# Input projection: four column tiles, instead of two, projected while the tokens are normalized

## The diff under test

Four column tiles are projected while the tokens are normalized, with up to two pieces after a tile's transposes. Each of the 24 pieces is stored by itself, from six places in `u_out`; `x_in`, `x_norm`, `h_full` now lie in one allocation, whose end is later the second row of results and whose start holds the residual pass's buffers, so that this pass starts after the last tile's transposes. The first two weight tiles are split by ScalarE ahead of the first tile of tokens, the next two after tiles 1 and 2. VectorE's order is written out as a loop over the tiles. The core of the diff (declarations, SyncE's final waits and the arguments that carry the slot left out):

```diff
+AHEAD_COLS = 4
 def projections_ahead():
     n = 0
     for t in range(N_TILES):
-        ahead = [n] if n < 2 * CHUNKS and last_tile_of(n // 2) < t else []
+        ahead = [i for i in range(n, min(n + 2, AHEAD_COLS * CHUNKS)) if last_tile_of(i // AHEAD_COLS) < t]
         n += len(ahead)
         yield t, ahead
-    yield None, range(n, 2 * CHUNKS)
+    yield None, range(n, AHEAD_COLS * CHUNKS)
...
+        early = m.sbuf("early", [P, 4 * D_MODEL + L])
+        x_in = early[:, :2 * D_MODEL].rearrange("p (s d) -> p s d", s=2)
+        x_norm = early[:, 2 * D_MODEL:4 * D_MODEL].rearrange("p (s d) -> p s d", s=2)
+        h_full = early[:, 4 * D_MODEL:6 * D_MODEL].rearrange("p (s k n) -> p s k n", s=2, k=KD)
+        res_x, res_gain = x_in[:, 0, :], x_norm
...
+        w_hi = m.sbuf("w_hi", [P, AHEAD_COLS, KD, P], F32R)
+        w_lo = m.sbuf("w_lo", [P, AHEAD_COLS, KD, P], F32R)
+        u_out = m.sbuf("u_out", [P, L])
+        u_rows = [u_out[:], early[:, 4 * D_MODEL:]]
...
@@ SyncE @@
-                load_x(2, 0)
-                with sp.Fori(0, (N_TILES - 3) // 2) as i:
-                    load_x(3 + 2 * i, 1)
-                    load_x(4 + 2 * i, 0)
+                waiting = []
+                for t, ahead in projections_ahead():
+                    if t is not None and t + 2 < N_TILES:
+                        load_x(t + 2, t % 2)
+                    if t in (0, 1):
+                        load_w(t + 2, t)
+                    for n in waiting:
+                        store_piece(n)
+                    waiting = ahead
                 for s in range(2):
-                    load_w(s + 2, s)
-                    store_u(s, s)
-                with sp.Fori(1, IN_TILES // 2 - 1) as i:
+                    load_w(AHEAD_COLS + s, s)
+                for n in waiting:
+                    store_piece(n)
+                with sp.Fori(AHEAD_COLS // 2, IN_TILES // 2 - 1) as i:
...
@@ GpSimd @@
+                pool.wait_ge(normed, N_TILES)
+                pool.wait_ge(transposed, N_TILES)
                 for row, v in enumerate((dram["ln0_g"], dram["ln0_b"])):
...
@@ ScalarE @@
+                def evacuate_piece(n):
                     act.wait_ge(proj_done, n + 1)
+                    if n >= CHUNKS:
+
+                        act.wait_ge(piece_stored[n % CHUNKS], 16 * (n // CHUNKS))
+                    act.activation(piece_place(n), proj[:, n % 4, :CHUNK], ACT.Copy).then_inc(evacuated, 1)
...
+                for j in range(2):
+                    weight_hi(j, j, 0)
                 act.wait_ge(gains_loaded, 16)
                 for t, ahead in projections_ahead():
                     if t is not None:
                         gains(t, t % 2, free=(t >= 2))
                         split_hi(t, t % 2)
                     if t in (1, 2):
-                        weight_hi(t - 1, t - 1, 0, free=False)
+                        weight_hi(t + 1, t - 1, 1)
                     for n in ahead:
-                        evacuate_chunk(n, n % 4, n % 2, n // 2)
-                weight_hi(2, 0, 1)
+                        evacuate_piece(n)
+                first_round, last_round = AHEAD_COLS // 2, IN_TILES // 2 - 1
+                weight_hi(AHEAD_COLS, 0, first_round)
+                weight_hi(AHEAD_COLS + 1, 1, first_round)
...
@@ VectorE @@
                 normalize(0, 0, free=False)
                 normalize(1, 1, free=False)
+                weight_lo(0, 0)
                 tile_stats(2, 0, 1)
...
                 weight_lo(1, 1)
...
+                for t in range(N_TILES):
+                    split_lo(t, t % 2)
+                    if t + 2 < N_TILES:
+                        normalize(t + 2, t % 2)
+                    if t in (1, 2):
+                        weight_lo(t + 1, t - 1)
+                    if t + 3 < N_TILES:
+                        tile_stats(t + 3, (t + 3) % 2, (t + 3) // 2)
...
@@ TensorE @@
                     if t is not None:
                         transposes(t, t % 2, free=(t >= 2))
                     for n in ahead:
-                        if n < 2:
+                        if n < AHEAD_COLS:
                             pe.wait_ge(w_lo_made, n + 1)
 
-                        pe.wait_ge(lo_made, last_tile_of(n // 2) + 1)
-                        project_chunk(n, n % 4, n % 2, n // 2)
-                with pe.Fori(1, IN_TILES // 2) as i:
+                        pe.wait_ge(lo_made, last_tile_of(n // AHEAD_COLS) + 1)
+                        project_chunk(n, n % 4, n % AHEAD_COLS, n // AHEAD_COLS)
+                with pe.Fori(AHEAD_COLS // 2, IN_TILES // 2) as i:
```

More of the change, by code:

```diff
@@ L121, in input_projection @@
         m = Memory(nc, stack, "inp")
-        x_in = m.sbuf("x_in", [P, 2, D_MODEL])
-        x_norm = m.sbuf("x_norm", [P, 2, D_MODEL])
+        early = m.sbuf("early", [P, 4 * D_MODEL + L])
[3 more added lines that the diff above has]
+        res_x, res_gain = x_in[:, 0, :], x_norm
         stats = m.sbuf("stats", [P, 2, 12])
         ln = m.sbuf("ln", [P, 2, 4])
-        h_full = m.sbuf("h_full", [P, 2, KD, P])
         h_hi = m.sbuf("h_hi", [P, KD, L], F32R)
@@ L159, in input_projection @@
         u_stored = m.sems("u_stored", 2)
+        piece_stored = m.sems("piece_stored", CHUNKS)
         res_gains = m.sem("res_gains")
@@ L167, in input_projection, with piece_place @@
         meta, x, w_in, u_t = dram["meta"], dram["x"], dram["w_in"], dram["u_t"]
+        def piece_place(n):
+            c = n % CHUNKS
+            return u_out[:, CHUNK * c:CHUNK * (c + 1)]
         def w_columns(j):
@@ L190, in store_u, with store_piece @@
                 def store_u(j, slot):
-                    ahead = isinstance(j, int) and j < 2
-                    sp.wait_ge(evacuated, 2 * CHUNKS if ahead else CHUNKS * j + CHUNKS)
-                    sp.dma_start(u_t[ds(P * j, P), :], u_out[:, slot, :]).then_inc(u_stored[slot], 16)
+                    sp.wait_ge(evacuated, CHUNKS * j + CHUNKS)
+                    sp.dma_start(u_t[ds(P * j, P), :], u_rows[slot]).then_inc(u_stored[slot], 16)
+                def store_piece(n):
+                    c, j = divmod(n, AHEAD_COLS)
+                    sp.wait_ge(evacuated, n + 1)
+                    sp.dma_start(u_t[P * j:P * (j + 1), CHUNK * c:CHUNK * (c + 1)], piece_place(n)
+                                 ).then_inc(piece_stored[n % CHUNKS], 16)
                 load_x(0, 0, free=False)
@@ L214, in _ @@
                 for s in range(2):
-                    sp.wait_ge(u_stored[s], 16 * (IN_TILES // 2))
+                    sp.wait_ge(u_stored[s], 16 * (IN_TILES - AHEAD_COLS) // 2)
+                for c in range(CHUNKS):
+                    sp.wait_ge(piece_stored[c], 16 * AHEAD_COLS)
             @block.gpsimd
@@ L281, in split_hi, with weight_hi @@
                     act.activation(h_hi[:, :, ds(start_of(t), n)], h_full[:, slot, :, :n], ACT.Copy).then_inc(hi_made, 1)
-                def weight_hi(j, slot, round_, free=True):
+                def weight_hi(j, slot, round_):
                     act.wait_ge(w_loaded[slot], 16 * (round_ + 1))
-                    if isinstance(j, int) and j == 2:
-                        act.wait_ge(proj_done, 2 * CHUNKS - 1)
-                    elif free:
+                    at = slot
+                    if isinstance(j, int) and j < AHEAD_COLS:
+                        at = j
+                    elif isinstance(j, int) and j < AHEAD_COLS + 2:
+                        act.wait_ge(proj_done, AHEAD_COLS * (CHUNKS - 1) + slot + 1)
+                    else:
@@ L290, in weight_hi @@
                         act.wait_ge(proj_done, CHUNKS * (j - 1))
-                    act.activation(w_hi[:, slot], w_stage[:, slot], ACT.Copy).then_inc(w_hi_made, 1)
-                def evacuate_chunk(n, bank, slot, c):
+                    act.activation(w_hi[:, at], w_stage[:, slot], ACT.Copy).then_inc(w_hi_made, 1)
+                def evacuate_piece(n):
                     act.wait_ge(proj_done, n + 1)
-                    act.activation(u_out[:, slot, c * CHUNK:(c + 1) * CHUNK], proj[:, bank, :CHUNK],
-                                   ACT.Copy).then_inc(evacuated, 1)
+                    if n >= CHUNKS:
+                        act.wait_ge(piece_stored[n % CHUNKS], 16 * (n // CHUNKS))
+                    act.activation(piece_place(n), proj[:, n % 4, :CHUNK], ACT.Copy).then_inc(evacuated, 1)
@@ L299, in evacuate @@
                 def evacuate(j, slot, round_):
-                    act.wait_ge(u_stored[slot], 16 * round_)
+                    if not isinstance(j, int) or j >= AHEAD_COLS + 2:
+                        act.wait_ge(u_stored[slot], 16 * (round_ - AHEAD_COLS // 2))
                     for c in range(CHUNKS):
-                        evacuate_chunk(CHUNKS * j + c, (CHUNKS * slot + c) % 4, slot, c)
+                        act.wait_ge(proj_done, CHUNKS * j + c + 1)
+                        if isinstance(j, int) and j == AHEAD_COLS:
+                            act.wait_ge(piece_stored[c], 16 * AHEAD_COLS)
```

(29 more changed lines are left out.)

## The computation

```python
def layer_norm(x, g, b):
    mu = jnp.mean(x, axis=-1, keepdims=True)
    var = jnp.mean(jnp.square(x - mu), axis=-1, keepdims=True)
    return (x - mu) * lax.rsqrt(var + LN_EPS) * g + b

# x (1, 2048, 1024), meta (16, 1024), w_in (1024, 3328), all float32
h = layer_norm(jnp.concatenate([m, x], axis=1), ln0_g, ln0_b)   # 2064 tokens
u = jnp.einsum('bld,dn->bln', h, w_in)                          # the input projection
# then attention and Fourier mixing on u, gates, an expert-choice MoE, two more norms
```

## Where the time went without the edit

| what | value |
|---|---|
| median time of three runs | 3511.0 us |
| the profiled execution, its time | 3504.85 us |
| the profiled execution, its span | 3503.2 us |
| TensorE busy, share of the span | 3142.1 us, 90% |
| TensorE's granted clock, mean of the span | 0.945 |
| first matmul of the first piece | 34.13 us |
| ScalarE takes the twelfth piece out of PSUM | 117.51 us, for 0.46 us |
| next weights' high half on ScalarE | 117.86 us, for 1.05 us |
| one tile on ScalarE: gains and bias, high half | 2.9 us, 1.06 us |
| low half of a tile on VectorE | 1.23 us |

### One profiled run, no edit

How to read it: one execution, slowest core, us unless ns; L and a number is a source line. 1 busy time by engine, 2 the same in 40 slices (tenths; PEclk the granted TensorE clock), 3 DMA queues, 4 the chain that set the end, 5 groups by cost and what they waited for, 6 DMA issues and landing times. The chain is left out here.

```text
span 3503.2 us, 61032 instructions
## 1 busy us (share of the span) xinstructions
PE 3142.1 (90%) x24484; PEld 3069.2 (88%) x24484; DVE 1700.8 (49%) x3124; ACT 1371.5 (39%) x2323; POOL 756.4 (22%) x524
## 2 busy tenths in 40 slices
PE   6899999788957999945999999999999999999980
PEld 5899999778856888835999999999999999999980
DVE  6100000167854565544555555555555555555537
ACT  6211111167752433402444444444444444444422
POOL 1466200144411232221011101111011110111016
PEclk9999999889978999966999999999999999999995
DMA  3333222356643333323666656666666666666635
GB/s 116 129 128 127 93 72 72 106 114 141 141 126 128 124 111 120 111 75 90 191 175 196 200 186 195 183 191 201 196 180 180 200 197 191 186 190 198 192 93 208
DMA packets 491110, 530.18 MB, mean 151 GB/s; under 512 B 77136, under 2 KB 454880, under 8 KB 486928
## 3 DMA queue, kind: packets, MB, share of 16 engines
q1 hardware_dynamic: 407264, 432.49, 40.5%
q0 software_dynamic: 81328, 86.25, 9.6%
q10 hardware_dynamic: 2304, 8.39, 0.6%
HBM read 440.06 MB, written 86.66 MB: 150 GB/s over the span
## 5 line engine op out<-in xcount | busy, mean ns | idle before, releaser
L2044 DVE TENSOR_TENSOR moe_w_lo<-moe_stage,moe_w_hi 128x2048 fp32r<-128x2048 f32 (+1 forms) x320 | 653.4, 2075 | 325.7 <-ACT moe_w_hi L1987 325.2
L1896 PE MATMUL moe_sums<-moe_x_lo,moe_w_hi 128*128 128x258 f32 x3072 | 759.8, 285 | 3.7 <-DVE moe_x_lo L2060 3.5
L1897 PE MATMUL moe_sums<-moe_x_hi,moe_w_hi 128*128 128x258 f32 x3072 | 752.8, 282 | 0.0
L1896 PEld LDWEIGHTS moe_sums<-moe_x_lo,moe_w_hi 128*128 128x128 f32 x3072 | 583.6, 190 | 5.2 <-DVE moe_x_lo L2060 5.0
L1987 ACT ACTIVATE moe_w_hi<-moe_stage 128x2048 fp32r<-128x2048 f32 (+1 forms) x320 | 542.7, 1733 | 106.0 <-DMA moe_stage<-in_w_e_down 74.9
L1897 PEld LDWEIGHTS moe_sums<-moe_x_hi,moe_w_hi 128*128 128x128 f32 x3072 | 582.2, 190 | 0.0
L1901 PE MATMUL moe_sums<-moe_x_hi,moe_w_lo 128*128 128x258 f32 x3072 | 432.3, 283 | 0.0
L100 PE MATMUL inp_proj<-inp_h_hi,inp_w_lo 128*128 128x344 f32 x1248 | 403.2, 323 | 16.4 <-DVE inp_h_lo L357 13.6
L101 PE MATMUL inp_proj<-inp_h_lo,inp_w_hi 128*128 128x344 f32 x1248 | 402.8, 323 | 0.0
L102 PE MATMUL inp_proj<-inp_h_hi,inp_w_hi 128*128 128x344 f32 x1248 | 401.6, 322 | 0.0
L1901 PEld LDWEIGHTS moe_sums<-moe_x_hi,moe_w_lo 128*128 128x128 f32 x3072 | 395.3, 190 | 0.0
(11 more groups left out here) (220 smaller groups left out, 5790.8 us busy)
## 6 DMA issues: line engine op xcount, KB each, us to landing
moe_stage<-in_w_e_gate SPq DMA_DIRECT2D x96, 1024.0 KB, 7.4
moe_stage<-in_w_e_up SPq DMA_DIRECT2D x96, 1024.0 KB, 8.2
moe_stage<-in_w_e_down SPq DMA_DIRECT2D x128, 768.0 KB, 11.5
u_t<-inp_u_out SPq DMA_DIRECT2D x26, 1032.0 KB, 5.0
mrg_gate<-u_t SPq DMA_DIRECT2D x56, 256.0 KB, 3.1
inp_w_stage<-in_w_in SPq DMA_DIRECT2D x26, 512.0 KB, 6.1
mid_early_fold<-in_seq_dft POOLq DMA_DIRECT2D x24, 350.4 KB, 5.6
inp_x_in<-in_x SPq DMA_DIRECT2D x16, 512.0 KB, 3.4
```

Source lines behind the costliest of these rows:

```text
L1896: pe.matmul(out, w, x_lo[:, k, :], start=first and n == 0, stop=False)
L1897: pe.matmul(out, w, x_hi[:, k, :], start=False, stop=False)
L2044: dve.tensor_tensor(w_lo[:, s, :w], stage[:, s, :w], w_hi[:, s, :w].bitcast(F32), ALU.subtract).then_inc(w_lo_made, 1)
```

## Measured

Change in run time: -0.42%.

The changed kernel is faster: median 3489.09 us of 13 runs (3481.3 to 3491.11), against 3504.67 us of the kernel before (13 runs beside them, 3493.19 to 3514.33). The ratio is 0.9958, 95% interval 0.9947 to 0.997, about 14.7 us. The profiled execution has a span of 3488.1 us (before 3503.2). In a second batch on one chip the same two kernels gave 0.9967 (0.9955 to 0.9979), about 11.6 us.

A forecast was written before the change was run, and what follows sets the result against it. TensorE was taken to bound the input projection: 33.6 + 24 x 3.72 + 13 x 0.8 + three gaps of 4.9 + four slow starts of 1.6 = 154.4 us against 162.1, 7.7 us less, so 3503 us, range 3495 to 3510.

The forecast's parts named there:

- TensorE sets the end of the stage: Input projection: TensorE bounds it, running 129 matmuls in 20 us at clock 1.00 after the tokens, 3.72 us per piece of 24.
- Three gaps of about 4.9 us remain, each with a slow start of 1.6 us: TensorE idles about 4.9 us ahead of the second, fourth and fifth group; the sum counts four slow starts of 1.6 us.
- The sum: Input projection: start, 24 pieces, 13 transpose groups, three gaps and four slow starts give 154.4 us, against 162.1 before.
- its own account of the kernel before: First to twelfth piece: 83.4 us, with 44.6 for pieces, 9.5 for twelve transpose groups, 29 lost to waits and lower clock.
- Splitting the first weights early moves the first piece by perhaps 0.5 us: Start of the input projection: first piece perhaps 0.5 us sooner; splitting two more weights takes most of that back.
- What the stage saves comes off the whole: Input projection ends before the next stage begins, so its saving of 7.7 us should shorten the whole kernel, to 3503.3 us.
- ScalarE holds the tokens back at every tile: Rival, input projection: 1 us lost in each of 17 tiles, giving 3520 us; chance of slower 0.07.
- The later residual pass and the piecewise stores: Input projection: the piecewise stores and the later residual pass on GpSimd were put off the path.

## Looking back

### Why the prediction was right or wrong

**The main cause.** The kernel takes 14.7 us less (11.6 us in a second batch), and about half of it was found in the changed stage. The input projection ended 9.2 us sooner in one pair of traces and 4.6 us in the other (663.9 and 662.2 us before, 654.7 and 657.6 us changed; its end is the moment when ScalarE begins to take the last piece out of PSUM), for two reasons that the runs took apart. First, twelve more pieces in TensorE's gaps: from the first piece to the point where 24 pieces are done and the next weights are split, kernels with two columns ahead need 130.3 us on average of four traces, those with four columns 124.7 us on average of four, 5.6 us less. In the first pair of traces, where the gain is 6.8 us, 3.7 us of it is idling of TensorE, 13.4 instead of 17.1 us. With the old start kept (the first two weight tiles split behind the tokens' tiles 1 and 2) and the pieces added the stage ended at 656.1 us. Second, the first piece itself begins 2.5 us sooner, at 31.66 instead of 34.13 us, and everything behind it moves along. With two columns ahead and only the new start (the first two weight tiles split before the first tokens) the first piece came at 28.66 us and the stage ended at 656.2 us. The two gains are not the sum of these two runs, since splitting four weight tiles instead of two ahead of and among the first tokens costs 2.8 to 3.0 us of the earlier start. One of the changed kernel's two traces also lost 2.7 us again behind the 24 pieces, at a lower clock; the other did not.

**TensorE sets the end of the stage, at the rate of 129 matmuls in 20 us: right.** From the first column tile after the tokens to the stage's end it took 543.6 us for 144 pieces in the first trace of before and 498.3 us for 132 in the first of changed, 3.78 us a piece in both, where 3.72 was used.

**Three gaps of about 4.9 us remain, each with a slow start of 1.6 us: right.** The changed kernel shows 4.47 us of TensorE idle ahead of the second, fourth and fifth group, with two tiles' transposes just before, and the two pieces behind such a gap take 9.4 us instead of 7.8. The forecast put the end of 24 pieces at 154.4 us; the next column tile's start, 156.38 us, less its wait of 2.83 us is 153.6 us. In part that is luck. Counted from the first piece, 120.8 us were forecast and 121.9 measured; the earlier first piece made up for it. The sum also takes 13 groups of transposes behind the first piece, where its own account of the kernel before takes 12; both traces show 12.

**Splitting the first weights early moves the first piece by perhaps 0.5 us: wrong, it was 2.5 us.** The step looked at ScalarE's work and not at VectorE's order. The kernel before, VectorE, with what it waited for:

```profile
18.76 1.22 DVE L357 TENSOR_TENSOR inp_h_lo<-inp_h_full,inp_h_hi 128x1024 fp32r<-128x1024 f32 x1 [0.30 <-ACT inp_h_hi L281]
19.91 1.22 DVE L363 TENSOR_TENSOR inp_w_lo<-inp_w_stage,inp_w_hi 128x1024 fp32r<-128x1024 f32 x1
24.54 1.23 DVE L363 TENSOR_TENSOR inp_w_lo<-inp_w_stage,inp_w_hi 128x1024 fp32r<-128x1024 f32 x1 [3.41 <-ACT inp_w_hi L291]
25.68 0.81 DVE L347 TENSOR_SCALAR inp_x_norm<-inp_x_in,inp_ln 128x1024 f32<-128x1024 f32 x1
```

Tile 3 could have been normalized at about 21 us; VectorE stood for the second weight tile until 24.54 us, and TensorE idled 7.89 us ahead of tile 3's transposes, a gap that the sum took as given. The changed kernel, same engine:

```profile
19.59 1.22 DVE L395 TENSOR_TENSOR inp_h_lo<-inp_early,inp_h_hi 128x1024 fp32r<-128x1024 f32 x1
21.24 0.81 DVE L385 TENSOR_SCALAR inp_early<-inp_early,inp_ln 128x1024 f32<-128x1024 f32 x1 [0.44 <-POOL inp_ln L247]
21.97 0.16 DVE L387 COPY kept_ln<-inp_ln 128x4 f32<-128x4 f32 x1
22.17 1.23 DVE L402 TENSOR_TENSOR inp_w_lo<-inp_w_stage,inp_w_hi 128x1024 fp32r<-128x1024 f32 x1
```

No low split of weights waits among the first tokens any more. Moving the second one behind tile 3's normalization alone gave 1.5 us of the first piece, because VectorE then stood 2.68 us ahead of tile 4's statistics. Splitting the weights ahead of the tokens is not needed for it: with each split one tile apart among the tokens, ahead of nothing that waits, the first piece came at 30.09 us, 1.6 us before the changed kernel's.

**What the stage saves comes off the whole: the step that failed most.** 7.7 us were forecast, all of it from the input projection. That stage gave 9.2 and 4.6 us in the two pairs of traces, 6.9 on average, so this term was about the right size, though its parts were not: 0.5 us of start and 7.2 us of filled gaps were forecast, 2.5 and 5.6 us measured; the whole changed by 14.7 us, and by 11.6 us in the second batch. The time behind the stage was put at no change, and it changed. The attention stage, whose code is the same, took 347.0 and 348.2 us in two traces of before and 341.7 and 342.0 us in two of the changed kernel, counted from the end of the input projection to the start of VectorE's last read of `mid_sums`. In single traces of the other kernels it took 347.8 us with one split moved, 344.7 us with two columns and the new start, 344.9 us with the splits among the tokens, 341.3 us with four columns and the old start.

The totals repeat for each kernel, but what they are made of does not. The stage in the two traces of before, then in the two of the changed kernel: length, busy us (instructions) of TensorE, its weight loads, VectorE, ScalarE and GpSimd, then TensorE's clock, DMA share and GB/s.

```profile
663.90:1010.90 347.00, 292.15 (x2130) 279.76 (x2130) 242.78 (x776) 238.41 (x640) 146.73 (x124) 0.91 0.56 132
662.20:1010.40 348.20, 294.27 (x2130) 281.65 (x2130) 242.49 (x776) 238.33 (x640) 146.61 (x124) 0.90 0.56 131
654.70:996.40 341.70, 292.87 (x2130) 279.97 (x2130) 240.28 (x776) 238.40 (x640) 147.34 (x124) 0.90 0.56 134
657.60:999.60 342.00, 289.21 (x2130) 276.72 (x2130) 242.58 (x775) 238.04 (x640) 146.47 (x124) 0.91 0.57 134
```

In the first pair TensorE idles 48.8 instead of 54.9 us and is busy 0.7 us longer: the gain is idling. In the second it idles 52.8 instead of 53.9 us and is busy 5.1 us less, for the same 2130 matmuls at a clock of 0.91 instead of 0.90, with about 61 us of the stage at the lower of its two levels instead of 72: there the gain is mostly clock. Two traces of one kernel differ by up to 4.0 us in idling, so that the equal lengths, 341.7 and 342.0 us, may be chance; that the change itself shortens this stage isn't shown. VectorE's low split of the queries runs 17 times, 1.22 us each as a rule but 2.7 to 3.3 us in some; the 17 take 30.5 and 29.8 us in the traces of before, 27.8 and 28.0 in the changed kernel, 2.3 us less. This isn't shown to be a cause either: in the kernel with the splits among the tokens the 17 took 31.3 us, and its attention stage was still 2.7 us shorter on average than the kernel's before. Why the whole gained more than the stage is open.

**The level it was counted from.** The forecast of 3503 us was taken from the three first times, 3507.73 to 3514.33. Medians over more runs of the same kernel are 3504.67, 3504.33 and 3504.19 us, 6.3 to 6.8 us lower than the 3511.0 us used. The miss of 13.9 us is thus 6.3 us of level and 7.6 us of effect, the effect being the 15.6 us between the two medians. 3511.0 times the measured ratio is 3496 us, within the range given.

**ScalarE holds the tokens back at every tile, the way to a slower kernel: didn't come.** In the changed kernel TensorE is at 20.00 of 20 us from 60 to 80 us, ScalarE at 9.99. The later residual pass and the piecewise stores ended no wait of TensorE there either.

### What to carry to other kernels

An engine that serves two streams in program order can hold the longer one back through one instruction of the other: look for the engine that stood still ahead of the work that TensorE waited for, and place the side stream's instructions where their inputs have long been made. When gaps are to be filled, count from the first filled instruction to the last, and the start ahead of it separately; the two were worth 5.6 and 2.5 us here, and tried alone they did not add up. A stage whose code isn't touched was 6 us shorter in both traces of the changed kernel, once by idling and once by clock, so a gain of that size is read from several traces stage by stage, idling and busy time apart, and a forecast in absolute times needs more than three times of the kernel before.

### What the runs showed of the hardware

**Two engines that seem to exclude one another, and a loser that changes.** The kernel before, in the attention stage: GpSimd's two DMA issues, VectorE's low split of the queries, GpSimd's low split of the keys.

```profile
933.43 0.58 POOL L754 DMA_DIRECT2D four_t<-mid_early_in  x1 [5.07 <-DVE mid_early_in L1018]
934.01 0.56 POOL L756 DMA_DIRECT2D four_t<-mid_early_in  x1
934.18 3.34 DVE L949 TENSOR_TENSOR mid_q_split<-mid_q_raw,mid_q_split 64x1024 fp32r<-64x1024 f32 x1
934.58 1.85 POOL L761 TENSOR_TENSOR mid_k_lo<-mid_k_raw,mid_k_hi 128x768 fp32r<-128x768 f32 x1
```

The changed kernel, the same four instructions of the same tile:

```profile
920.51 0.58 POOL L784 DMA_DIRECT2D four_t<-mid_early_in  x1 [4.42 <-DVE mid_early_in L1048]
921.09 0.56 POOL L786 DMA_DIRECT2D four_t<-mid_early_in  x1
921.26 1.22 DVE L979 TENSOR_TENSOR mid_q_split<-mid_q_raw,mid_q_split 64x1024 fp32r<-64x1024 f32 x1
921.66 2.54 POOL L791 TENSOR_TENSOR mid_k_lo<-mid_k_raw,mid_k_hi 128x768 fp32r<-128x768 f32 x1
```

The starts stand to one another within 0.01 us as before (0.17 and 0.40 us apart), and yet one time VectorE takes 3.34 and GpSimd 1.85 us, the other time 1.22 and 2.54 us. In the first case VectorE ends 1.09 us after GpSimd, about its own length; in the second GpSimd ends 1.72 us after VectorE. Elsewhere in the changed kernel GpSimd's low split begins at 778.96 us for 1.84 us and VectorE's at 779.02 us for 2.86 us, and VectorE again ends 1.08 us after GpSimd. That looks like one waiting for the other to finish, and not like a shared rate; no run moved the two apart to test it. The Trainium skill, "SBUF — State Buffer", section "Who interferes with whom", states it: a VectorE instruction with two SBUF inputs contends with a GpSimd instruction that reads SBUF, and such contention is "an exclusive lock". The traces agree with the exclusion, with VectorE's 3.34 us against 1.22. The same section of the Trainium skill says that the order of issue decides who blocks; the recorded starts don't tell this order apart, for VectorE's stands first in both.

**The same wait, two clocks.** After an idle time of 2.83 us ahead of the fifth column tile, the first matmul took 0.42 us in one trace of the changed kernel and 0.65 us in the other, with a granted clock from 150 to 200 us of 1.00 and 0.93. From that matmul to the stage's end it was 498.3 against 501.0 us. In both the engine had been busy with pieces and the last transposes for over 30 us before. The lower of the two levels, 1.2 instead of 2.4 GHz, thus cost 2.7 us in one of these two executions and nothing in the other; the two other kernels with four columns, one trace each, had 1.00 there.
